# A two-layer hybrid backbone on eight cores: order of the first norms, of the value tiles, and the last scaling shared with GpSimd

## The chip, the cores and the metric

The kernel runs on the 8 cores of one Trainium2 chip. Each core works on one element of the batch and exchanges nothing with the others. The metric is the device time of the slowest core in microseconds (us). A core has TensorE (PE, with its weight loads as PEld), VectorE (DVE), ScalarE (ACT), GpSimd (POOL) and the queue engine SyncE (SP). Each runs its own list of instructions in order and waits on semaphores for the others.

## The reference, cut to what matters

```python
for l in range(2):                                   # x: 2048 latent tokens, h: 256 context tokens
    hx = modulate(rmsnorm(x, norm_mix[l]), sh1, sc1) # block 0 of the kernel is h, blocks 1 to 4 are x
    hc = modulate(rmsnorm(h, norm_mix[l]), csh1, csc1)
    ox, oc = token_mix(hx, hc, ...)  # retention | latent attention (softmax) | pooling, then one output matrix
    x = x + g1 * ox
    x = x + g2 * sq_relu_mlp(modulate(rmsnorm(x, norm_mlp[l]), sh2, sc2), w_ff1[l], w_ff2[l])
    if l == 0: h = the same two updates
return rmsnorm(x, norm_final)        # x * rsqrt(mean(x*x) + eps) * norm_final
```

`token_mix` projects the normed tokens to retention keys, values and pooling inputs, latent-attention queries and a compressed key/value, and so on. Retention needs a state after each tile of 128 tokens. The attention reads all 2304 tokens (18 tiles) as keys and values.

## The kernel before

Everything is feature-major: `X[:, c, t]` holds channel group c (8 groups of 128) of token t in f32, `H` the normed and shifted version in bf16. Tokens come in five blocks: block 0 has 256 context tokens, blocks 1 to 4 have 512 latent ones. Block 0 of `x` is loaded first, then 1, 2, 3, 4 by SP (`load_x`); GpSimd's queue loads the weights.

One layer has three phases, each a list of steps that every engine walks in the same order, skipping what is not its own: `mix_plan` (projections, retention, pooling), `attention_plan`, `mlp_plan`.

**Steps of a norm.** `G` (four per block): ScalarE squares two channel groups of X into `sqn`. `E`: TensorE sums them over partitions with a matrix of ones (eight products), ScalarE makes `rsn`, one over the root, by Ln and Exp. `P` (eight per block): VectorE makes `tmpn` = X times gain times `rsn` (line 1130), ScalarE adds the shift and writes `H`. There are two `tmpn`, two `rsn`, one `sqn`.

**Steps of the key stage**, a round for each block b: `k` (two key products over H of block b), `ks` (the half-swap for the rotary key, VectorE does the rotation), `vu` (values and pooling inputs, one per tile), and of the block before `kt` (transposes of keys) and `st` (retention states). `merge` deals the lists of a round evenly into each other. `("A", j)` is a matrix-vector product of the modulation; slices 4 and 5 of it lie in H of blocks 3 and 4 until then. `centre(0)` on VectorE makes the centred value weights behind the last `P` of block 1; `vu` needs them. TensorE's `k` of block b waits for the last H of block b.

In the list before, layer 0 begins with the norms of blocks 0 and 1 in full and the sums of block 2. Round 0 then has no norm work. Rounds 1 and 2 hold the eight `P` of block b+1, then the four `G` of block b+2, and end with `E` of b+2 and `A`. Round 3 holds the `P` of block 4.

**Pool weights.** Behind the states comes a stretch with the compressed keys (`c`, `cs`, `kp`, `ks2`) merged with `folded` (four products `wc` that fold the pool weights into the output weights; they need `WpT`, which VectorE makes from a matrix loaded on GpSimd's queue) and then `pool` of the first block.

**Value tiles.** `Vt` multiplies one tile of tokens with the value weights; even tiles are copied to `vaug` by VectorE (line 1305), odd ones by ScalarE. `K` are the keys of the attention, `w` the output products of the retention, which VectorE adds to X (line 468). The list of a layer's mix ends with the eight `w` of block 4 and then `Vt` 8 to 17. Late steps take PSUM banks 4 to 7 in turn. The attention begins with two queries `Q` (TensorE into bank 7, VectorE to `qTh`), then scores `S` of three tiles in banks 0 to 2 or 3 to 5, ScalarE's exponential into `PT`, products with the values `V` into bank 6. The first `S` waits for all `Vt` copies and for the ones that GpSimd sets in `vaug`.

**The end.** With the last MLP products (`f2`, updates of X at line 468) the final norm runs: `G`, `E` and for each block `F`, eight channels of X times `AFin` times `rsn` in one VectorE instruction into `ost` (line 1399, both tensors in SBUF), each followed by a store of 256 KB on SP's queue (line 1624), issued in the order of blocks and channels. `on_pool` says False, so all 32 are VectorE's and four `ost` buffers turn; GpSimd's loop for this work, two products for each channel (X times `rsn`, then times `AFin`), stands idle in the code.

## Time and profile before

| what | value |
|---|---|
| median of 3 runs | 2292.92 us (2290.29 to 2294.88) |
| profiled execution, own time | 2295.24 us |
| its span on the slowest core (core 0) | 2293.7 us |
| spans of the eight cores | 2281.0 to 2293.7 us |
| granted TensorE clock, by core | 0.954 to 0.957 |
| PE busy | 1978.8 us, 86% |
| DVE busy | 1191.4 us, 52% |
| ACT busy | 1118.3 us, 49% |
| POOL busy | 188.8 us, 8% |

Times inside the profile are counted from the span's start on core 0. A timeline row stands for a run of like instructions: start, length over all of them, engine, line, operation, output <- inputs, shapes, count, and in brackets how long the engine was idle before and what released it. The chain of work that ended last runs over PE for 70% of the span, over ACT for 10%, DVE 8%, issue 7% and DMA 4%.

### The profile page before, as it was taken

What the parts mean: (1) busy time and instruction counts of PE and PEld (TensorE: products, weight loads), DVE (VectorE), ACT (ScalarE), POOL (GpSimd) and SP (SyncE); (2) the same over time, 40 slices, a digit from 0 to 9 for tenths busy, and PEclk for the clock granted to TensorE, in tenths of its full rate; (3) what the DMA queues carried; (4) which work ended last, traced back from release to release, by engine and by line L of the source; (5) the groups of instructions that cost most, each with busy time, mean ns of one, the idle gap of its engine ahead of it and who ended that gap; (6) DMA issues with size and microseconds to landing.
All of it is one profiled execution on the core that took longest, in us unless ns stands there. A gap on an engine that the chain in (4) does not pass through costs nothing.

```text
span 2293.7 us, 40876 instructions; the slowest of 8 cores (2281.0 to 2293.7 us)
## 1 busy us (share of the span) xinstructions
PE 1978.8 (86%) x14524; PEld 999.4 (44%) x14778; DVE 1191.4 (52%) x2028; ACT 1118.3 (49%) x1374; POOL 188.8 (8%) x243
## 2 busy tenths in 40 slices
PE   1678878899987999999998877789988799999995
PEld 0234334555543454554553433345554344444442
DVE  1465566222235666656677655722213656655667
ACT  2544456989986211112137344589999721111123
POOL 1013131000000000000000122300000000000000
PEclk9989989999998999999999989899999899999998
DMA  9714112420062245454100321210002322222004
GB/s 174 169 33 75 28 34 53 73 41 2 2 91 39 44 56 84 65 74 74 19 10 10 54 54 38 58 20 2 2 2 38 56 37 38 37 37 37 1 1 147
DMA packets 85953, 109.42 MB, mean 48 GB/s; under 512 B 8128, under 2 KB 62912, under 8 KB 85504
## 3 DMA queue, kind: packets, MB, share of 16 engines
q0 software_dynamic: 67968, 71.05, 21.0%
q1 hardware_dynamic: 17792, 35.75, 4.9%
q8 instruction: 127, 2.08, 0.4%
q14 instruction: 66, 0.54, 0.1%
HBM read 169.18 MB, written 8.39 MB: 77 GB/s over the span
## 4 chain that ended last, share of the span: by engine, by line
PE 70%; ACT 10%; DVE 8%; issue 7%; DMA 4%; POOL 0%; DVEq 0%; ACTq 0%; POOLq 0%; SPq 0%
PE psS L524 52%; PE psO L524 8%; PE psT L524 6%; ACT PT L885 6%; PE psO L805 3%; DVE X L468 3%; DMA wadaA<-w_ada 2%; ACT sqn L885 1%; DVE tmpn L1130 1%; DMA WpTf<-wpoolT 1%; ACT H L885 1%; DVE tmp L1130 1%; DMA rope<-ropeP 1%; DVE psS L1101 1%; DMA wadaC<-w_ada 0%
## 5 line engine op out<-in xcount | busy, mean ns | idle before, releaser
L885 ACT ACTIVATE PT<-psS 128x1536 bf16<-128x1536 f32 (+1 forms) x392 | 532.9, 1479 | 51.6 <-PE psS L524 48.3
L468 DVE SCALAR_TENSOR_TENSOR X<-psS,modT,X 128x512 f32<-128x512 f32 (+1 forms) x581 | 406.8, 719 | 105.7 <-PE psS L524 85.8
L524 PE MATMUL psS<-H,W 128*128 128x512 bf16 (+1 forms) x1931 | 424.1, 373 | 25.1 <-ACT H L885 22.3
L885 ACT ACTIVATE rl<-psS 128x512 f32<-128x512 f32 (+1 forms) x246 | 141.0, 573 | 583.1 <-PE psS L524 577.6
L524 PE MATMUL psS<-h,W 128*128 128x512 bf16 (+1 forms) x1936 | 422.9, 367 | 2.4 <-issue 0.2
L524 PE MATMUL psS<-qTh,kTm 128*128 128x512 bf16 (+1 forms) x1065 | 293.6, 378 | 40.2 <-ACT PT L885 30.6
L1101 DVE TENSOR_TENSOR h<-rl 128x512 bf16<-128x512 f32 (+1 forms) x288 | 190.1, 661 | 257.9 <-ACT rl L885 257.7
L524 PEld LDWEIGHTS psS<-H,W 128*128 128x128 bf16 x1968 | 194.5, 99 | 240.5 <-issue 38.7
L524 PEld LDWEIGHTS psS<-h,W 128*128 128x128 bf16 x1976 | 192.6, 98 | 209.0 <-issue 1.6
L805 PEld LDWEIGHTS psO<-vaug,PT 128*128 128x128 bf16 x4640 | 188.9, 98 | 117.2 <-issue 46.4
L805 PE MATMUL psO<-vaug,PT 128*128 128x65 bf16 x4640 | 205.3, 194 | 18.9 <-DVE otok L1101 12.2
L1101 DVE TENSOR_TENSOR qTh<-psT,ropeQ 128x512 bf16<-128x512 f32 (+1 forms) x72 | 47.7, 662 | 267.0 <-PE psT L524 266.9
L524 PEld LDWEIGHTS psS<-qTh,kTm 128*128 128x128 bf16 x1168 | 87.8, 97 | 93.3 <-issue 47.3
L468 DVE SCALAR_TENSOR_TENSOR X<-psT,modT,X 128x512 f32<-128x512 f32 (+1 forms) x94 | 67.2, 714 | 81.6 <-PE psT L524 81.6
L468 DVE SCALAR_TENSOR_TENSOR X<-psO,modT,X 128x512 f32<-128x512 f32 (+1 forms) x117 | 84.0, 718 | 28.5 <-PE psO L524 25.0
L885 ACT ACTIVATE H<-tmpn,modT 128x512 bf16<-128x512 f32 (+1 forms) x80 | 53.4, 679 | 59.2 <-DVE tmpn L1130 56.6
L524 PE MATMUL psO<-H,W 128*128 128x512 bf16 (+1 forms) x329 | 77.6, 377 | 5.0 <-ACT H L885 3.4
L524 PE MATMUL psO<-h,W 128*128 128x512 bf16 (+1 forms) x320 | 78.8, 366 | 0.4
L885 ACT ACTIVATE sqn<-X 128x1024 bf16<-128x1024 f32 (+1 forms) x76 | 73.5, 1002 | 11.1 <-DMA X<-xT 5.7
L1524 POOL DMA_DIRECT2D W<-w_ff x16 | 14.1, 884 | 754.8 <-DVE qTh L1101 420.9
L524 PE MATMUL psS<-sqn,ones 128*128 128x512 bf16 (+1 forms) x131 | 38.2, 445 | 39.8 <-ACT sqn L885 39.4
L885 ACT ACTIVATE rl<-psO 128x512 f32<-128x512 f32 (+1 forms) x42 | 24.0, 572 | 97.4 <-PE psO L524 97.4
(282 smaller groups left out, 1951.9 us busy)
## 6 DMA issues: line engine op xcount, KB each, us to landing
W<-w_ff POOLq DMA_DIRECT2D x32, 1024.0 KB, 10.7
wadaB<-w_ada POOLq DMA_DIRECT2D x12, 1024.0 KB, 10.1
X<-xT SPq DMA_DIRECT2D x4, 2048.0 KB, 15.2
rope<-ropeR SPq DMA_DIRECT2D x16, 512.0 KB, 3.4
outT<-ost SPq DMA_DIRECT2D x32, 256.0 KB, 2.4
wadaC<-w_ada POOLq DMA_DIRECT2D x6, 1024.0 KB, 9.8
wadaA<-w_ada POOLq DMA_DIRECT2D x4, 1024.0 KB, 26.3
rope<-ropeP SPq DMA_DIRECT2D x8, 512.0 KB, 3.7
```

Of the source, the lines that this page charges most:

```text
L468: return e.scalar_tensor_tensor(out=X[:, oc, t0:t0 + n], in0=src, scalar=mod(l, gvi, oc, 1 if bi == 0 else 0), in1=X[:, oc, t0:t0 + n], op ...
L524: return e.matmul(out, lhsT, rhs, start=start, stop=stop)
L805: o = e.matmul(psO[:, qt * 65:(qt + 1) * 65], PT[c % 3][:, j, qt * 128:(qt + 1) * 128], vaug[:, kt, h, :], start=first and qt == 0 and j = ...
L885: return e.activation(out=out, in_=in_, func=func, **kw)
L1101: return e.tensor_tensor(out=out, in0=a, in1=b, op=op)
L1130: e.scalar_tensor_tensor(out=tmp[c % 2][:, 0:n], in0=X[:, c, t0:t0 + n], scalar=A[:, l, c, w:w + 1], in1=rsn[bi % 2][:, 0:n], op0=ALU.mult ...
L1524: e.dma_start(out=W1[g % 3][:, :, :], in_=w1[:, :, g * 512:(g + 1) * 512]).then_inc(*s.up("W1%d" % (g % 3), (l, g), 16))
```

## The change

Five edits.

1. Layer 0, norms: the list starts with the norm of block 0, the sums of block 1 and the first three `P` of block 1. Round 0 now holds the other five `P` of block 1 and the `G` of block 2 and ends with `E` of block 2. Rounds 1 and 2 hold first the `G` of block b+2, then the `P` of block b+1.
2. Layer 0: pooling of block 0 is merged ahead of the four `wc`; layer 1 keeps its order.
3. Value tiles 13 to 17 are merged with the eight `w` of block 4, and 8 to 12 come last.
4. The first `S` waits for the keys only (and `kpe` of block 4) and frees banks 0 to 2, the second frees 3 to 5; the waits for the value copies and the ones stand at the first `V`.
5. `on_pool` gives GpSimd the odd channels of blocks 1 to 3 and channels 3 and 7 of block 4: 14 of the 32. Each engine has four `ost` buffers. `rsn` is free again when both engines have read it.

```diff
     if l == 0:
-        out += norm_sums(0, "mix") + norm_parts(0, "mix") + norm_sums(1, "mix") + norm_parts(1, "mix") + norm_sums(2, "mix")
+        out += norm_sums(0, "mix") + norm_parts(0, "mix") + norm_sums(1, "mix")
...
         if l == 0:
-            nrm = norm_parts(b + 1, "mix") + [("G", b + 2, i, "mix") for i in range(4) if b < 3] if 1 <= b < 4 else []
+            nrm = [("G", b + 2, i, "mix") for i in range(4) if b < 3]
+            if b == 0:
+                out += norm_parts(1, "mix")[0:3]
+                nrm = norm_parts(1, "mix")[3:8] + nrm
+            elif b < 4:
+                nrm += norm_parts(b + 1, "mix")
...
-        if l == 0 and b in (1, 2):
-            out += [("E", b + 2, "mix"), ("A", 3 + b)]
+        if l == 0 and b < 3:
+            out += [("E", b + 2, "mix")] + ([("A", 3 + b)] if b else [])
...
-    out += merge(shared(2) + shared(3) + shared(4) + shared(5), folded + pool(qblocks[0]))
+    out += merge(shared(2) + shared(3) + shared(4) + shared(5), folded + pool(qblocks[0]) if l else pool(qblocks[0]) + folded)
...
-            out += [("w", b, oc) for oc in range(8)] + V[8:]
+            out += merge([("w", b, oc) for oc in range(8)], V[13:]) + V[8:13]
...
-        return False
+        return c % 2 == 1 if bi < 4 else c in (3, 7)
...
                     if c == 0:
-                        e.wait_ge(*s.at("act", ("Vt", l, NT - 1)))
-                        e.wait_ge(*s.at("dve", ("Vt", l, NT - 2)))
-                        e.wait_ge(*s.at("pool", ("vones", l)))
-                        for b in range(7):
+                        e.wait_ge(*s.at("act", ("K", l, 4, 7)))
+                        e.wait_ge(*s.at("pool", ("kpe", l, 4)))
+                    if c < 2:
+                        for b in range(3 * c, 3 * c + 3):
                             free(b)
...
+                    if c == 0:
+                        e.wait_ge(*s.at("act", ("Vt", l, 11)))
+                        e.wait_ge(*s.at("dve", ("Vt", l, 12)))
+                        e.wait_ge(*s.at("pool", ("vones", l)))
                     if first:
                         free(6)
...
                 e.wait_ge(*s.at("dve", last[k]))
+                if last[k][1][0] == "fin":
+                    e.wait_ge(*s.at("pool", last[k]))
...
-                    if c == 7:
+                    if c == 6:
                         s.up("dve", ("tf", ("fin", l), bi, 7), 0)
...
-        for k in range(4):
+        for k in range(8):
             e.wait_ge(*s.at("out%d" % k, tile_in[k]))
```

## Rows read from the trace of the kernel before

**Rows 1.** Timeline, PE, key rounds: start, length, engine, line, work, count, idle before.

```profile
82.38 1.89 PE L524 MATMUL psT<-H,Wk 128*128 128x512 bf16 x7
...
103.70 3.57 PE L524 MATMUL psS<-sqn,ones 128*128 128x512 bf16 x8 [5.44 <-ACT sqn L885]
...
108.34 2.00 PE L524 MATMUL psS<-H,Wk 128*128 128x512 bf16 x7 [0.24 <-ACT rsn L885]
...
131.38 3.57 PE L524 MATMUL psS<-sqn,ones 128*128 128x512 bf16 x8 [4.96 <-ACT sqn L885]
...
136.03 1.82 PE L524 MATMUL psT<-H,Wk 128*128 128x512 bf16 x7 [0.24 <-ACT rsn L885]
...
156.48 3.30 PE L524 MATMUL psT<-H,Wk 128*128 128x512 bf16 x8 [3.93 <-ACT H L885]
```

**Rows 2.** Timeline, DVE, the same stretch.

```profile
67.81 2.28 DVE L1148 TENSOR_REDUCE vmean<-Wstage 128x32 f32<-128x2048 f32 x1
...
70.48 2.77 DVE L1101 TENSOR_TENSOR Wvu<-Wstage,vmean 128x256 bf16<-128x256 f32 x8
...
97.89 0.28 DVE L1259 COPY Ub<-psS 128x128 f32<-128x128 f32 x1
...
127.05 0.28 DVE L1259 COPY Ub<-psS 128x128 f32<-128x128 f32 x1
```

**Rows 3.** Timeline, ACT: second pair of block 1's shifts, block 2's squares.

```profile
63.98 1.38 ACT L885 ACTIVATE H<-tmpn,modT 128x512 bf16<-128x512 f32 x2 [0.29 <-DVE tmpn L1130]
...
68.61 3.88 ACT L885 ACTIVATE sqn<-X 128x1024 bf16<-128x1024 f32 x4
```

**Rows 4.** POOL's issue of Wk, and its landing by tile.

```profile
52.39 0.88 POOL L1417 DMA_DIRECT2D Wk<-w_in_ext  x1 [46.07 <-DMA X<-xT]
...
DMA to landing us min/median/max: 14.2/14.2/14.2
```

**Rows 5.** Timelines of DVE and PE at the pool weights, layer 0.

```profile
185.40 0.48 DVE L1105 TENSOR_SCALAR WpT<-WpTf,psc 128x128 bf16<-128x128 f32 x2 [2.22 <-DMA WpTf<-wpoolT]
189.32 0.75 DVE L1267 SCALAR_TENSOR_TENSOR ckvn<-psS,kvn,rsc 128x512 bf16<-128x512 f32 x1 [3.44 <-ACT rsc L885]
...
186.13 0.38 PE L524 MATMUL psS<-Woutp,WpT 128*128 128x512 bf16 x1 [2.31 <-DVE WpT L1105]
```

**Rows 6.** Timelines of DVE and PE where the attention of layer 1 begins.

```profile
1495.62 0.69 DVE L1305 CAST vaug<-psO 128x512 bf16<-128x512 f32 x1
...
1498.11 0.93 PE L524 MATMUL psT<-cqn,Wuq 128*128 128x512 bf16 x2 [0.94 <-DVE qTh L1101]
```

**Rows 7.** Timelines, ACT and DVE, the last 50 us.

```profile
2243.21 0.63 ACT L885 ACTIVATE rsn<-rsn 128x512 f32<-128x512 f32 x1
...
2261.03 3.90 ACT L885 ACTIVATE sqn<-X 128x1024 bf16<-128x1024 f32 x4 [1.65 <-DVE X L468]
...
2269.63 0.63 ACT L885 ACTIVATE rsn<-rsn 128x512 f32<-128x512 f32 x1
...
2279.64 0.63 ACT L885 ACTIVATE rsn<-rsn 128x512 f32<-128x512 f32 x1
...
2276.79 2.73 DVE L1399 SCALAR_TENSOR_TENSOR ost<-X,AFin,rsn 128x512 f32<-128x512 f32 x4
...
2287.92 3.03 DVE L1399 SCALAR_TENSOR_TENSOR ost<-X,AFin,rsn 128x512 f32<-128x512 f32 x4 [0.35 <-DMA outT<-ost]
```

**Rows 8.** Stage view: busy us by engine (count), PE clock, DMA share, GB/s.

```profile
2288.00:2292.00 4.00, 0.00 (x0) 0.00 (x0) 2.82 (x4) 0.00 (x0) 0.00 (x0) 0.50 0.87 319
```

**Rows 9.** Groups, POOL by form: busy us, mean ns, idle before.

```profile
L1490 POOL TENSOR_TENSOR qd<-qT,tabQ 128x512 bf16<-128x512 bf16 x32 | 37.2, 1161 | 110.6 <-DVE qT L1101 107.2
```

**Rows 10.** Tile Sf, 90 to 170 us: min/median/max ns; and timelines around one.

```profile
L1469 POOL CAST Sf<-Sst x12: 295/614/621, 96.9 to 169.3; 128x128 bf16<-128x128 f32 x12
...
96.65 0.74 DVE L1130 SCALAR_TENSOR_TENSOR tmpn<-X,A,rsn 128x512 f32<-128x512 f32 x1
...
96.94 0.61 POOL L1469 CAST Sf<-Sst 128x128 bf16<-128x128 f32 x1 [12.72 <-DVE Ub L1259]
```

## The prediction

> **What bounds the kernel now.** I read the page first: PE is busy 86% of the span and carries 70% of the chain that ended last, so most of the 2293.7 us (attention and MLP) is bound by TensorE and ScalarE and none of the five edits touches it. Whatever is won or lost must lie where the chain leaves PE: at the two ends of the span and at the seams of a phase. I read the timelines there, engine by engine.
>
> In the key rounds of layer 0 TensorE starts the keys of block 1 at 82.38, of block 2 at 108.34, of block 3 at 136.03 and of block 4 at 156.48 [rows 1]: rounds of 26.0, 27.7 and 20.4 us. Rounds 1 and 2 end alike: VectorE is done with its list at 98.2 and 127.3 [rows 2], TensorE too, and then everyone waits for the four squares (5.44 and 4.96 us idle on PE), for eight sums of 3.57 us, for `A` and for the next root [rows 1]. Round 3 has no squares and is 6 to 7 us shorter.
>
> At the other end the last sixteen scalings run on VectorE from 2276.79 to 2290.95, with gaps in which it waits for stores to give back one of four buffers [rows 7]; the DMA engines are 87% busy there at 319 GB/s [rows 8]. That stretch is bound by the stores and only a little by VectorE.
>
> **The change part by part.** All times below are of the profiled execution (2295.24 us, span 2293.7); the median of the runs is 2.3 us less and I carry differences over to it unchanged.
>
> *Round 0 (edit 1).* TensorE now takes `k` of block 0 in the middle of block 1's shifts. Four of the eight shifts are done at 65.36 [rows 3]. The next thing on ScalarE is the copy of `k(0,0)`, and that product needs Wk, which lands at 52.39 + 14.2 = 66.6 [rows 4]. I give the product 1.8 us (one of twice the width took 1.89 back to back [rows 1], this one starts after idling), so ScalarE stands until 68.5 instead of going on, 3.1 us, and VectorE behind it, for it has two `tmpn`. Block 1's shifts end at about 71.9, not 68.6 [rows 3]. VectorE's `centre` starts behind the last `tmpn` and takes 67.81 to 73.25 = 5.4 us [rows 2], so now until 76.6. `vu(0,0)` waits for it, and three of block 2's squares stand behind its copy on ScalarE. TensorE had been idle, so I price this first `vu` at the 3.57 us that eight products cost after a wait [rows 1], done at 80.1; then ScalarE copies and squares (two squares 2.0, a copy 0.6, a square 1.0, by 3.88 for four [rows 3]) until 84.1; sums of block 2 until 86 (short) or 87.8 (3.57). Keys of block 1 then start at 86 to 88 against 82.38: a **loss of 4.6 us**, bounds 2 (if Wk or the centring cover less) and 7.
>
> *Rounds 1 and 2 (edit 1).* The squares now come first and the sums at the end of the round find them ready; what the next `k` waits for is the last H. So the round lasts as long as VectorE's list plus one shift (0.7, half of a pair in [rows 3]) plus what the squares put in front of it. VectorE's list took 98.2 - 82.4 = 15.8 and 127.3 - 108.3 = 19.0 [rows 1, 2]. The squares are 3.9 us on ScalarE, spread between the raw key copies on which VectorE's rotation waits, so they cost between 0 and 3.9; I take 1.5 to 1.8, since VectorE has key scalings to do meanwhile and the old ping-pong of shift and raw copy is gone. Round 1: 15.8 + 0.7 + 1.5 = 18 against 26.0, **gain 8.0** (5.6 to 9.5). Round 2: 19.0 + 0.7 + 1.8 = 21.5 against 27.7, **gain 6.2** (4.1 to 8.0); that is a little over the square-less round 3 of 20.4, as it should be. The sums and `A` (3.57 + 1.0) lie beside VectorE's last shifts. The moved steps' DMAs: block 4's x is issued behind `centre`, 3.4 us later, and is not needed before about 105; the two modulation slices still wait for block 3's x. Both stay hidden. After `k(3)` all that follows is relative to it, loads included, so the difference is carried to the end. Sum of edit 1: -4.6 + 8.0 + 6.2 = **9.6 us gained**, bounds 2.7 and 15.5.
>
> *Pool weights (edit 2).* TensorE waits 2.31 us at the first `wc` for `WpT` [rows 5], and the sums of the compressed keys stand behind it. With the pooling ahead, TensorE goes on; VectorE is still in front of WpT until 185.88, then waits 3.44 for a root that ScalarE could not make earlier [rows 5]. That root comes about 2 us earlier (the wait less the pooling products put before it). **Gain 2.0**, bounds 0 (if the next block's rotary table is what is late) and 2.3.
>
> *Values and scores (edits 3 and 4).* The first scores are not held by the values. In order stand: VectorE's last `vaug` cast, ending 1496.31 [rows 6], then the query products, `qTh` on VectorE, the second query (PE waits 0.94 for `qTh`, [rows 6]), then `S`. VectorE has eight `w` updates and five casts in either order, back to back, so its last cast ends when it did, and in layer 1 the last `Vt` takes bank 7 as before, which the first query needs. The waits that edit 4 removes are over by then. What is late next is the same query. In layer 0 bank 7 falls to a tile that ScalarE copies, so the query may start one cast (0.69, [rows 6]) earlier. The ones in `vaug` come one or two updates later, ahead of the first `V`. **Gain 0.5**, bounds 0 and 1.4.
>
> *Final scaling (edit 5).* GpSimd gets 14 channels, 28 products. No row shows a 128x512 f32 product on it; nearest is `qd`, 128x512 in bf16 with an f32 table, 1.161 us [rows 9]. I take 1.16 and about 0.1 to issue, a pitch of 1.27; the upper bound is twice that, 2.32, as the bytes double. Taken alone, 28 x 1.27 = 35.6 us from the first root at 2243.84 to about 2280; each block's part fits between the roots (2243.84, 2259.4, 2270.3, 2280.3 [rows 7]), block 4's two channels would end at 2285.4, the stores would bind and the end would come 2 us earlier than now.
>
> But the two engines get in each other's way. GpSimd's cast `Sf` takes 0.295 us at least and 0.614 in the median; the long ones are those that fall on a `tmpn` of VectorE, as at 96.94, ending just after VectorE's instruction that began at 96.65 [rows 10]. `tmpn` has the very form of the final scaling, two f32 tensors in SBUF. So I let each such instruction and each GpSimd product exclude the other. (The Trainium skill, "SBUF — State Buffer", Who interferes with whom, states it as a rule: a VectorE instruction with two SBUF inputs contends with a GpSimd one that reads SBUF, the later of them waiting out the other. By that rule offloading here buys little. The trace agrees, 0.61 against 0.295.) From 2243.84 VectorE has 18 scalings and 4 squarings of `rl` of about 0.7: 22 x 0.7 = 15.4; 35.6 + 15.4 = 51.0, so the last product ends at 2294.8 against 2290.95: **3.9 us lost**. Since GpSimd's idle moments absorb a little I take 3.5. In front of that nothing is won: VectorE drops four scalings (2.6 us) before block 3's update is done, which would let ScalarE's squares start up to 1.65 us earlier [rows 7], but its own scalings wait about as long for products in flight. Bounds of edit 5: 2.5 gained, 8 lost.
>
> Sum: -9.6 - 2.0 - 0.5 + 3.5 = **-8.6 us**: 2286.6 for a profiled execution like this one, 2292.9 - 8.6 = **2284.3** as a median.
>
> **The rivals.**
>
> A. *The engines do not exclude each other at the end.* For it: only `Sf`, a short cast, shows it, and no VectorE row is lengthened. Against it: the same instruction form. Then the end gains 2 instead of losing 3.5: 2292.9 - 9.6 - 2.0 - 0.5 - 2.0 = 2278.8.
>
> B. *The start wins little.* The squares put their full 3.9 into each round and the wait for Wk and the centred weights costs 7, so edit 1 stands at its lower bound of 2.7, and edit 2 gives 1: 2292.9 - 2.7 - 1.0 + 3.5 = 2292.7, no change. For it: ScalarE is in order and each `vu` copy now has squares around it. Against it: 10 us of plain waiting for squares go.
>
> C. *GpSimd's f32 products are the bound: slower.* Place: the last 50 us. At 2.32 plus issue and exclusion (15.4/28 = 0.55) the pitch is 3.0 and 28 of them end at 2243.84 + 84 = 2328, 37 us late; with 12 won before that gives 2318. It decides the sign from a pitch of (2290.95 + 12.1 - 2243.84)/28 = 2.1 on. SP makes it worse, as stores are issued in channel order behind GpSimd's. Against it: nothing says that f32 is slower than the f32 table product already in `qd`.
>
> **How the numbers follow.** Forecast 0.45, A 0.22, B 0.20, C 0.08, and 0.05 for a start that wins its upper bound with a kind end (2274). About 0.2%, 4.6 us, can be told from no change, so faster means under 2288.3. Forecast (but 0.02), A, the last and a quarter of B are faster: 0.75; the rest of B and 0.02 the same: 0.17; C slower: 0.08. The range of 2276 to 2292 leaves out C, the farthest of the last case and a part of B's upper half. The likeliest case alone has 2280 to 2288.
>
> **What would show it.** In the trace of after: keys of block 1 later, at 86 to 88, keys of blocks 2 and 3 at about 105 and 126.5; no wait for squares over 1 us in front of the sums of blocks 3 and 4, but a wait for H in front of `k`. TensorE's wait for WpT gone, the `ckvn` of block 1 2 us nearer to it. The first `S` of either layer as far behind VectorE's last cast as before. GpSimd's products at 1.1 to 1.3 us where VectorE is on PSUM work and at 1.8 or so beside scalings, the last one behind VectorE's last. Wrong it would be if `k(3)` came less than 5 us earlier, or if the stretch from the last update of X to the last store (2276.8 to 2293.7) grew by more than 8 us or shrank by over 3.

## The result and the profile after

| | before | after |
|---|---|---|
| median | 2294.73 us (20 runs) | 2281.76 us (20 runs) |
| ratio of undisturbed runs | | 0.9945, 95% interval 0.993 to 0.996 |
| profiled execution, own time | 2295.24 us | 2296.97 us |
| core 0: span, granted clock | 2293.7 us, 0.957 | 2278.5 us, 0.956 |

The change makes the kernel 12.6 us faster (0.0055 of 2294.73), interval 9 to 16. The forecast was 8.6 us faster, and 2284.3 us as a median. In the profiled execution of after, cores 4 to 7 ran disturbed, at granted clocks of 0.936 to 0.951, so every row of after below is of core 0, as those of before were:

```profile
core 0: 2278.5 us, clock 0.956
...
core 6: 2295.4 us, clock 0.951
...
die 0 (median of its cores): 2271.1 us, clock 0.958
die 1 (median of its cores): 2293.4 us, clock 0.942
```

**Key rounds.** Timeline of PE on core 0, after: start, length, engine, line, work, count, idle before. It answers [rows 1].

```profile
67.47 3.57 PE L529 MATMUL psS<-H,Wk 128*128 128x256 bf16 x16 [5.11 <-ACT H L894]
77.44 5.49 PE L529 MATMUL psS<-Wvu,H 128*128 128x512 bf16 x16 [6.41 <-DVE Wvu L1112]
85.17 1.89 PE L529 MATMUL psO<-sqn,ones 128*128 128x512 bf16 x8 [2.24 <-ACT sqn L894]
86.89 1.89 PE L529 MATMUL psT<-H,Wk 128*128 128x512 bf16 x7
...
99.50 1.89 PE L529 MATMUL psS<-sqn,ones 128*128 128x512 bf16 x8
104.57 2.60 PE L529 MATMUL psS<-H,Wk 128*128 128x512 bf16 x7 [2.40 <-ACT H L894]
...
120.92 1.90 PE L529 MATMUL psS<-sqn,ones 128*128 128x512 bf16 x8
125.99 3.19 PE L529 MATMUL psT<-H,Wk 128*128 128x512 bf16 x7 [2.39 <-ACT rsn L894]
...
147.81 3.57 PE L529 MATMUL psT<-H,Wk 128*128 128x512 bf16 x8 [3.93 <-ACT H L894]
```

The sums of blocks 3 and 4 (99.50, 120.92) have no bracket, and the keys wait 2.4 us for an H or a root: the 5 us waits of [rows 1] are gone. The sums also take 1.9 us instead of 3.57. Before, they came after TensorE had idled for 5 us and ran at a granted clock of 0.50 (103.7 to 107.3), which is 1.2 GHz; now TensorE was busy up to them and they run at 1.00 (99.5 to 101.4), which is 2.4 GHz. Rounds 1 and 2 last 104.57 - 86.89 = 17.7 and 125.99 - 104.57 = 21.4 us, against 26.0 and 27.7. Round 3 lasts 21.8, against 20.4.

What round 0 pays stands on ScalarE and VectorE. Timeline of ACT, core 0, after:

```profile
66.62 1.38 ACT L894 ACTIVATE H<-tmpn,modT 128x512 bf16<-128x512 f32 x2 [0.29 <-DVE tmpn L1141]
69.42 0.38 ACT L894 ACTIVATE kT<-psS 128x256 bf16<-128x256 f32 x1 [1.42 <-PE psS L529]
...
81.11 0.60 ACT L894 ACTIVATE vu<-psS 128x512 bf16<-128x512 f32 x1 [7.41 <-PE psS L529]
81.60 1.99 ACT L894 ACTIVATE sqn<-X 128x1024 bf16<-128x1024 f32 x2
```

Timeline of DVE, core 0, after:

```profile
71.85 2.28 DVE L1159 TENSOR_REDUCE vmean<-Wstage 128x32 f32<-128x2048 f32 x1
...
74.52 2.77 DVE L1112 TENSOR_TENSOR Wvu<-Wstage,vmean 128x256 bf16<-128x256 f32 x8
```

POOL's issue of Wk, after, and its landing by tile, as in [rows 4]:

```profile
55.03 0.88 POOL L1428 DMA_DIRECT2D Wk<-w_in_ext  x1 [48.66 <-DMA X<-xT]
...
DMA to landing us min/median/max: 12.1/12.1/12.1
```

ScalarE stands 1.42 us for the first product of block 0. That product waits for Wk: it lands at 55.03 + 12.1 = 67.1 and TensorE starts at 67.47. The bracket at 67.47 names an H of block 1, which the product does not read; but on all eight cores it starts 0.35 us behind the landing of Wk, while its distance to that H varies. Then ScalarE stands 7.41 us for `vu(0,0)`, which waits for the centring that ends at 77.29; three squares of block 2 stand behind its copy.

**A table by segment.** One core's rows can't tell small terms apart, so from the same timelines I read milestones on all eight cores and take medians (us). k1 to k4: start of the keys of blocks 1 to 4, from block 1's first square. px: first product of the folded pool weights with block 0. S0, S1: first scores of layers 0 and 1. root: end of the first final root. The last column is from all executions, not from the profile: the median span of the cores in those groups of four (0 to 3, 4 to 7) whose cores were all granted at least 0.95, less the same median of before in the same batch of runs (for after, which had no such batch, the before of e1 to e4, 2286.1).

| kernel | k1 | k2 | k3 | k4 | px - k4 | S0 - k4 | last update of X - root | end - last update | end - root | span, less before's |
|---|---|---|---|---|---|---|---|---|---|---|
| before | 30.1 | 55.5 | 83.2 | 103.9 | 44.6 | 215.7 | 32.9 | 16.6 | 49.5 | 0 |
| after | 33.3 | 51.2 | 71.8 | 93.9 | 45.0 | 213.0 | 31.5 | 18.0 | 49.1 | -14.8 |
| e1_norms | 33.5 | 51.0 | 71.4 | 93.4 | 45.8 | 216.9 | 32.9 | 17.5 | 50.5 | -9.6 |
| e2_no_gpsimd | 33.6 | 51.1 | 71.2 | 92.5 | 44.9 | 212.7 | 32.8 | 17.2 | 49.8 | -12.5 |
| e3_scaling | 29.6 | 55.3 | 83.0 | 103.4 | 44.8 | 215.3 | 31.5 | 17.9 | 49.1 | -1.3 |
| e4_seams | 29.7 | 55.5 | 83.2 | 103.5 | 44.2 | 213.8 | 32.8 | 16.9 | 49.8 | -3.4 |
| e5_psum_root | 33.5 | 51.0 | 71.2 | 92.7 | 44.7 | 214.3 | 31.9 | 16.1 | 47.6 | -13.7 |
| e6_values_behind | 30.4 | 47.8 | 69.0 | 91.0 | 44.5 | 212.6 | 31.5 | 18.0 | 49.1 | -15.5 |
| e7_eight_buffers | 34.1 | 51.8 | 71.3 | 93.1 | 45.0 | 214.2 | 32.9 | 14.6 | 47.4 | -12.4 |
| e8_waits_only | 29.9 | 55.5 | 83.1 | 103.7 | 45.0 | 216.4 | 32.9 | 16.6 | 49.6 | +0.6 |
| e9_vectore_eight | 30.4 | 47.8 | 69.0 | 91.0 | 44.2 | 212.2 | 32.7 | 14.4 | 47.0 | -18.1 |
| e10_split_root | 30.6 | 48.0 | 69.2 | 90.5 | 44.9 | 213.1 | 31.3 | 15.0 | 46.3 | -17.8 |
| e11_old_head | 30.0 | 47.5 | 67.8 | 89.1 | 44.8 | 214.3 | 30.6 | 18.1 | 48.8 | -16.8 |
| e12_pool_weights | 29.7 | 55.4 | 83.0 | 103.4 | 43.9 | 215.1 | 32.9 | 16.4 | 49.3 | -1.3 |

Single cores scatter about these medians: in before px - k4 goes from 43.3 to 47.6 and S0 - k4 from 214.9 to 219.0. In after, S0 - k4 is 211.9 to 215.7 on six cores and 230.8 and 232.9 on cores 4 and 5, the two with the lowest clock. The last column rests on 2 groups of four cores in e8 and e12, 6 in e7 and 10 to 34 in the others.

So 10.0 us are gained by k4, 2.7 between k4 and the first scores, 0.4 at the end. From S0 to S1 there are 1123.5 us before and 1124.3 after, from S1 to the root 741.3 and 741.9: nothing there but noise.

### The profile page after: what moved, and what is told of

The parts are those of the page before. It is cut to its first block, busy times and chain, and to the rows that moved or that the text cites. A ratio compares the mean times of both kernels' runs of the same rounds, so it can differ in the third digit from the quotient of the medians.

```text
span 2295.4 us, 40910 instructions; the slowest of 8 cores (2263.7 to 2295.4 us)
## 1 busy us (share of the span) xinstructions
PE 1991.5 (87%) x14524; PEld 1002.5 (44%) x14778; DVE 1193.7 (52%) x2014; ACT 1117.0 (49%) x1374; POOL 227.0 (10%) x271
## 3 DMA queue, kind: packets, MB, share of 16 engines
q0 software_dynamic: 67968, 71.05, 21.8%
## 4 chain that ended last, share of the span: by engine, by line
PE 70%; ACT 10%; DVE 8%; issue 7%; DMA 4%; POOL 0%; DVEq 0%; ACTq 0%; POOLq 0%; SPq 0%
PE psS L529 52%; PE psO L529 8%; PE psT L529 6%; ACT PT L894 6%; PE psO L814 3%; DVE X L473 2%; DMA wadaA<-w_ada 2%; DVE tmpn L1141 1%; ACT sqn L894 1%; ACT H L894 1%; DVE tmp L1141 1%; DVE psS L1112 1%; DMA X<-xT 1%; ACT rsc L894 0%; PE psT L532 0%
## 5 line engine op out<-in xcount | busy, mean ns | idle before, releaser
L894 ACT ACTIVATE PT<-psS 128x1536 bf16<-128x1536 f32 (+1 forms) x392 | 532.7, 1482 | 50.6 <-PE psS L529 47.5
L529 PE MATMUL psS<-H,W 128*128 128x512 bf16 (+1 forms) x1931 | 432.4, 378 | 25.2 <-ACT H L894 22.3
L529 PE MATMUL psS<-h,W 128*128 128x512 bf16 (+1 forms) x1936 | 433.0, 374 | 2.4
L529 PE MATMUL psS<-qTh,kTm 128*128 128x512 bf16 (+1 forms) x1065 | 293.8, 379 | 39.8 <-ACT PT L894 31.1
L529 PEld LDWEIGHTS psS<-h,W 128*128 128x128 bf16 x1976 | 195.0, 99 | 216.2 <-issue 34.9
L473 DVE SCALAR_TENSOR_TENSOR X<-psO,modT,X 128x512 f32<-128x512 f32 (+1 forms) x118 | 84.7, 718 | 29.7 <-PE psO L529 26.3
L1141 DVE SCALAR_TENSOR_TENSOR tmpn<-X,A,rsn 128x512 f32<-128x512 f32 (+1 forms) x80 | 54.3, 692 | 22.4 <-ACT rsn L894 15.9
```

The source lines that it names most:

```text
L473: return e.scalar_tensor_tensor(out=X[:, oc, t0:t0 + n], in0=src, scalar=mod(l, gvi, oc, 1 if bi == 0 else 0), in1=X[:, oc, t0:t0 + n], op ...
L529: return e.matmul(out, lhsT, rhs, start=start, stop=stop)
L894: return e.activation(out=out, in_=in_, func=func, **kw)
L1141: e.scalar_tensor_tensor(out=tmp[c % 2][:, 0:n], in0=X[:, c, t0:t0 + n], scalar=A[:, l, c, w:w + 1], in1=rsn[bi % 2][:, 0:n], op0=ALU.mult ...
```

## The experiments

### e1_norms: edit 1 alone

```diff
 # before, with only the list of layer 0's norms changed as in edit 1
```

> Edit 1 alone on the kernel before. Theory (the first rounds carry nearly all): 10 to 12 us faster, ratio 0.995 to 0.9955; from the first squares of block 1 to the keys of block 4 it takes 93 us instead of 104.5, in rounds of about 17.7, 21.4 and 21.8 us, and the last 50 us are as before. Rival (the end carries half of the gain): 5 to 6 us faster, ratio 0.9975.

Measured: ratio 0.9973 (0.9936 to 1.001), 2286.27 us. k4 comes at 93.4, 10.5 us earlier than before, S0 - k4 is 1.2 longer and the end 1.0. The whole gain by k4 belongs to edit 1. The rows leave -10.5 + 1.2 + 1.0 = -8.3 us, and the last column says -9.6; the wide interval of the time (-15 to +2) holds both and would also hold no change.

### e2_no_gpsimd: edits 1 to 4, the last scaling on VectorE

```diff
-        return c % 2 == 1 if bi < 4 else c in (3, 7)
+        return False
```

> Edits 1 to 4, the final scaling left on VectorE with four buffers. Theory (sharing the scaling is worth about 1 us, since the two engines exclude each other): 13 to 15 us faster than before, within 2 us of the full change; the stretch from the first root of the final norm to the end of the span is 49.9 us as before against 48.8 with the sharing. Rival (sharing carries 4 us or more): 8 to 10 us faster than before only. Forecast of the prediction (sharing loses 3.5): 16 us faster.

Measured: 0.9956 (0.9925 to 0.9987), 2284.68 us. Without the sharing the kernel is no faster than with it (0.9945; -12.5 against -14.8 in the last column). The end takes 49.8 us against 49.1 with the sharing. The 3.5 us that the forecast had the sharing lose are not there.

### e3_scaling: edit 5 alone

```diff
-        return False
+        return c % 2 == 1 if bi < 4 else c in (3, 7)
...
+                if last[k][1][0] == "fin":
+                    e.wait_ge(*s.at("pool", last[k]))
```

> Edit 5 alone. Theory: 0 to 2 us faster, ratio 0.999 to 1.000, not to be told from no change; VectorE's scalings 0.74 where GpSimd is idle and 1.5 beside its products. Rival (sharing carries a part): 4 us faster. Prediction: 3.5 us slower.

Measured: 0.9979 (0.9944 to 1.0015), 2293.69 us: no change that can be told. The table says where the two halves go: the last update of X comes 1.4 us earlier, the stretch behind it is 1.3 longer. Both read the same in the full change, so edit 5 is a gain in front and a loss behind.

The answer for the tile `ost` in after, core 0 (duration in ns, minimum/median/maximum):

```profile
L1410 DVE SCALAR_TENSOR_TENSOR ost<-X,AFin,rsn x18: 735/1521/1849, 2236.8 to 2274.3; 128x512 f32<-128x512 f32 x18
L1579 POOL TENSOR_TENSOR ost<-X,rsn x14: 1268/1706/1734, 2229.8 to 2270.6; 128x512 f32<-128x512 f32 x14
L1583 POOL TENSOR_TENSOR ost<-ost,AFin x14: 1039/1302/1357, 2231.2 to 2272.5; 128x512 f32<-128x512 f32 x14
```

The same instruction of VectorE takes 0.74 us or twice that, GpSimd's two products 1.27 or 1.71 and 1.04 or 1.30. The timelines tell when. DVE, core 0, after:

```profile
2259.55 1.61 DVE L473 SCALAR_TENSOR_TENSOR X<-psS,modT,X 128x512 f32<-128x512 f32 x2 [0.54 <-PE psS L529]
2261.09 13.91 DVE L1410 SCALAR_TENSOR_TENSOR ost<-X,AFin,rsn 128x512 f32<-128x512 f32 x10
```

POOL, core 0, after, the same stretch:

```profile
2256.47 1.27 POOL L1579 TENSOR_TENSOR ost<-X,rsn 128x512 f32<-128x512 f32 x1
2257.88 1.04 POOL L1583 TENSOR_TENSOR ost<-ost,AFin 128x512 f32<-128x512 f32 x1
...
2261.29 1.71 POOL L1579 TENSOR_TENSOR ost<-X,rsn 128x512 f32<-128x512 f32 x1
2263.15 1.30 POOL L1583 TENSOR_TENSOR ost<-ost,AFin 128x512 f32<-128x512 f32 x1
2264.41 1.71 POOL L1579 TENSOR_TENSOR ost<-X,rsn 128x512 f32<-128x512 f32 x1
...
2272.49 1.30 POOL L1583 TENSOR_TENSOR ost<-ost,AFin 128x512 f32<-128x512 f32 x1
```

While VectorE waits for TensorE or adds a tile from PSUM (up to 2261), GpSimd's products are short. From 2261.09 on, VectorE scales without a pause, and both engines are long. There a GpSimd channel takes 2264.41 - 2261.29 = 3.12 us, and VectorE 1.39 (13.91 / 10) a channel. Together that is 1/3.12 + 1/1.39 = 1.04 channels in a us, or 0.96 us a channel. VectorE undisturbed makes one in 0.66 (2.73 for four in [rows 7], with 0.74 for the first). While they overlap, two engines are slower than the one that is not disturbed.

### e4_seams: edits 2, 3 and 4

```diff
+    out += merge(..., folded + pool(qblocks[0]) if l else pool(qblocks[0]) + folded)
...
+            out += merge([("w", b, oc) for oc in range(8)], V[13:]) + V[8:13]
```

> Edits 2, 3 and 4 together, without 1 and 5. Theory: the pool weights give 2 us, the value tiles 1.4 in layer 0 and 0.7 in layer 1, in all 3 to 4 us, ratio 0.9983. The prediction had 2.5. Rival (a later wait takes it back): 0 to 1 us.

Measured: ratio 1.0032 (0.9996 to 1.0068), an interval that holds no change; by the time this is a miss, as both edits were to win. But S0 - k4 is 1.9 us shorter on the median core, and the end only 0.3 longer. What each execution's cores took settles it. The time is that of the slowest core, and in four of the seven executions behind the ratio two cores were granted only 0.939 to 0.948 and took 2301.3 to 2314.1 us, while the other six stayed at 2292.0 or less. In the groups of four cores that were all granted 0.95 or more the median core takes 2282.7 us, against 2286.1 in before: 3.4 us less, as the theory had it. The forecast had 2.5 for the three edits.

### e12_pool_weights: edit 2 alone

```diff
-    out += merge(shared(2) + ..., folded + pool(qblocks[0]))
+    out += merge(shared(2) + ..., folded + pool(qblocks[0]) if l else pool(qblocks[0]) + folded)
```

> Edit 2 alone. Theory: TensorE's wait of 2.3 us for the pool weights goes; from the landing of the pool matrix to the ckvn of block 1 on VectorE 1.1 us instead of 3.9, and from the keys of block 4 to the first output product of the pooling 2 us less than the 44.7 of before. Rival (the rotary table of the last block is late then): no change there.

Measured: 2291.93 us in one execution; px - k4 43.9 against 44.6, and S0 - k4 0.6 shorter. That is little against the scatter of the cores. In the kernels that have edit 1, the stretch from k4 to the first update of X in the last block's steps (S0 - k4 less 26.5 us, less 25.1 where edit 3 is in) is 1.2 to 3.3 shorter with edit 2 than in e1 (190.4). Timeline of DVE, core 0, after, for [rows 5]:

```profile
174.91 0.47 DVE L1116 TENSOR_SCALAR WpT<-WpTf,psc 128x128 bf16<-128x128 f32 x2
178.88 0.75 DVE L1278 SCALAR_TENSOR_TENSOR ckvn<-psS,kvn,rsc 128x512 bf16<-128x512 f32 x1 [3.49 <-ACT rsc L894]
```

and of PE, the same stretch:

```profile
181.71 0.38 PE L529 MATMUL psS<-Woutp,WpT 128*128 128x512 bf16 x1
...
192.81 0.38 PE L529 MATMUL psO<-mixP,Wc 128*128 128x256 bf16 x2 [1.52 <-ACT Wc L894]
```

TensorE's wait for `WpT` is gone (no bracket at 181.71, against 2.31 in [rows 5]), and that `ckvn` stands 31.1 us behind k4 instead of 32.8. The folded weights, which come later now, are what px waits for (1.52 for `Wc`). That wait is not new in size, for px stood as long in before:

```profile
203.29 0.38 PE L524 MATMUL psO<-mixP,Wc 128*128 128x256 bf16 x2 [1.44 <-DVE kpe L1101]
```

The 2.31 us are those of core 0. TensorE's wait for `WpT` in before is 0.14 to 3.74 us over the eight cores, 1.42 in the median, and `ckvn` comes 1.1 us earlier in e12 by the medians (29.9 behind k4 against 31.0).

### e8_waits_only: edit 4 alone, value tiles in the old order

```diff
                     if c == 0:
-                        e.wait_ge(*s.at("act", ("Vt", l, NT - 1)))
-                        e.wait_ge(*s.at("dve", ("Vt", l, NT - 2)))
-                        e.wait_ge(*s.at("pool", ("vones", l)))
-                        for b in range(7):
+                        e.wait_ge(*s.at("act", ("K", l, 4, 7)))
+                        e.wait_ge(*s.at("pool", ("kpe", l, 4)))
+                    if c < 2:
+                        for b in range(3 * c, 3 * c + 3):
                             free(b)
```

> The kernel before with edit 4 alone: the first scores wait for the keys, not for the values, whose order is as it was. Theory (the query, behind VectorE's last cast, is what is late): from VectorE's last update of X by block 4's products to the first scores nothing changes in either layer, within 0.2 us. Rival (the waits cost): 0.7 us or more earlier.

Measured: 2296.28 us in one execution. From VectorE's last cast to the first `S`, core 0: 3.11 us before, 2.58 with edit 4 alone, 1.88 in after; in layer 1 3.70, 3.18 and 3.04. PE timeline of e8:

```profile
374.19 0.38 PE L524 MATMUL psT<-cqn,Wuq 128*128 128x256 bf16 x2 [0.68 <-DVE qTh L1105]
374.87 0.38 PE L524 MATMUL psS<-qTh,kTm 128*128 128x256 bf16 x2 [0.31 <-issue]
```

and of after, the same place:

```profile
362.80 0.38 PE L529 MATMUL psT<-cqn,Wuq 128*128 128x256 bf16 x2 [0.68 <-DVE qTh L1112]
363.49 0.38 PE L529 MATMUL psS<-qTh,kTm 128*128 128x256 bf16 x2 [0.31 <-issue]
```

Before, the same `S` stood idle 0.84 us. The last product of the value tiles had been over for 3 us (369.01 + 0.38), so nothing that the removed waits waited for was late, and still 0.5 us goes in each layer, on every core. In front of the first `S` stood ten waits, now five: that a wait which is met already has a price on TensorE is what is left to explain it; no run changes their number alone to show it. In the time of the one execution it can't be seen (2296.28 us; before 2296.78 in the same batch, as median). The other 0.7 in layer 0 is the query going one cast (0.69) earlier.

### e5_psum_root: the full change, VectorE reads the root from PSUM

```diff
-                    e.scalar_tensor_tensor(out=ost[k][:, 0:n], in0=X[:, c, t0:t0 + n], scalar=AFin[:, c:c + 1],
-                                           in1=rsn[bi % 2][:, 0:n], ...)
+                    e.scalar_tensor_tensor(out=ost[k][:, 0:n], in0=root(bi), scalar=AFin[:, c:c + 1],
+                                           in1=X[:, c, t0:t0 + n], ...)
```

ScalarE writes the root a second time, into a PSUM bank.

> The full change, and ScalarE writes the final root a second time into a PSUM bank, from which VectorE reads it, so that its scaling has one tensor in SBUF and one in PSUM instead of two in SBUF; GpSimd still reads SBUF. Theory (two SBUF tensors on VectorE are what excludes GpSimd): VectorE's scaling takes 0.75 everywhere instead of 1.5, GpSimd's products 1.27 and 1.04 instead of 1.7 and 1.3, and from the first root to the end it is 1 to 2 us less than with the full change (48.8), the stores being the bound then. Rival (GpSimd slows VectorE whatever it reads, or PSUM costs the same): durations stay at 1.5 and 1.7, the end where it was.

Measured: 0.9941 (0.9925 to 0.9957). Tile `ost`, core 0, e5:

```profile
L1587 POOL TENSOR_TENSOR ost<-X,rsn x14: 1261/1268/1722, 2222.2 to 2259.8; 128x512 f32<-128x512 f32 x14
L1591 POOL TENSOR_TENSOR ost<-ost,AFin x14: 1039/1040/1302, 2223.6 to 2261.2; 128x512 f32<-128x512 f32 x14
L1418 DVE SCALAR_TENSOR_TENSOR ost<-psT,AFin,X x14: 736/748/752, 2228.6 to 2264.0; 128x512 f32<-128x512 f32 x14
...
  DMA outT<-ost: 3.3, 4
```

With one operand out of SBUF the long durations are gone on both engines, at the same work. So the contention is about VectorE's second tensor in SBUF. (The Trainium skill, "SBUF — State Buffer", Who interferes with whom, has a VectorE instruction with at most one SBUF input, outside its two-port performance modes, not contend with GpSimd; the trace agrees, 0.748 and 1.27 against 1.52 and 1.71.) The end is 1.5 us shorter than in after (47.6 against 49.1); what ends VectorE's idle time now is stores giving back one of four buffers, 3.3 us.

### e7_eight_buffers: edits 1 to 4, VectorE alone with eight buffers

```diff
-            k_ = 4 * p_ + made[p_] % 4
+            k_ = made[p_] % 8
```

> Edits 1 to 4, all scalings on VectorE, but eight output buffers instead of four. Theory (the last 17 us are bound by the stores): from the last update of X to the end 16 us instead of 16.8, VectorE's ten waits for stores gone but the last store landing nearly as late. Rival (the buffers are the bound): 14 us or less.

Measured: 0.9941 (0.9922 to 0.996). The stretch behind the last update is 14.6 us, against 17.2 in e2 with four buffers. The sixteen last scalings run without one wait. Timeline of DVE, core 0, e7:

```profile
2255.13 10.68 DVE L1408 SCALAR_TENSOR_TENSOR ost<-X,AFin,rsn 128x512 f32<-128x512 f32 x16
```

Stage view of e7, core 0 (busy us of PE, PEld, DVE, ACT and POOL with counts, PE clock, DMA share, GB/s):

```profile
2259.00:2263.00 4.00, 0.00 (x0) 0.00 (x0) 4.00 (x7) 0.00 (x0) 0.00 (x0) 0.68 1.05 396
2263.00:2267.00 4.00, 0.00 (x0) 0.00 (x0) 2.81 (x5) 0.00 (x0) 0.00 (x0) 0.50 1.06 383
```

The stores move 383 to 396 GB/s where [rows 8] had 319. The stage that I had called bound by the stores was bound by the number of stores in flight, that is by the four buffers. By the rows of the end that change of one line is worth 2.4 us (49.8 to 47.4) and the second engine 0.7 (49.8 to 49.1). Over the whole kernel e7 doesn't show it: 0.9941 against 0.9945, and -12.4 against e2's -12.5 in the last column, with a stretch from k4 to S0, which the buffers don't touch, that is 1.5 us longer than in e2.

### e6_values_behind: the full change, block 0's values behind the sums of block 2

```diff
-        main += [("vu", b, tb) for tb in tiles_of(b)]
+        vus = [("vu", b, tb) for tb in tiles_of(b)]
+        if l or b:
+            main += vus
...
-            out += [("E", b + 2, "mix")] + ([("A", 3 + b)] if b else [])
+            out += [("E", b + 2, "mix")] + ([("A", 3 + b)] if b else vus)
```

> The full change, with the two value tiles of block 0 behind the sums of block 2 instead of in front of three of its squares. Theory (three squares stand behind the copies of these tiles, which stand behind the centred weights): sums of block 2 start about 23 us behind the first square of block 1 instead of 30.5, keys of block 1 at 30 instead of 33, and the 3 us are kept to the end: 3 us less than the full change. Rival (round 1 is then bound by TensorE or ScalarE, which takes it back): keys of block 2 where they were, at 50.

Measured: 0.9927 (0.9914 to 0.994). ACT timeline of e6, core 0:

```profile
73.22 1.99 ACT L896 ACTIVATE sqn<-X 128x1024 bf16<-128x1024 f32 x2
75.12 0.36 ACT L896 ACTIVATE kT<-psS 128x256 bf16<-128x256 f32 x1
75.38 1.99 ACT L896 ACTIVATE sqn<-X 128x1024 bf16<-128x1024 f32 x2
```

The four squares are done at 77.4, not held by the copy of `vu(0,0)`. k1 is 30.4 (after 33.3, before 30.1) and the 2.9 us are kept: k4 is 91.0 against 93.9. Nearly all of round 0's loss was the values' wait for the centred weights, with the squares behind it. The time agrees in sign, but the interval overlaps that of the full change (0.993 to 0.996).

### e11_old_head: the full change, the head and round 0 of before

```diff
-        out += norm_sums(0, "mix") + norm_parts(0, "mix") + norm_sums(1, "mix")
+        out += norm_sums(0, "mix") + ... + norm_sums(1, "mix") + norm_parts(1, "mix") + norm_sums(2, "mix")
...
-                out += norm_parts(1, "mix")[0:3]
-                nrm = norm_parts(1, "mix")[3:8] + nrm
+                nrm = []
```

> The full change, but the head of the list and round 0 as before: block 1 and the sums of block 2 ahead of the first keys; squares first only in rounds 1 and 2. Theory (round 0's reorder loses what waiting for Wk and the centred weights costs, rounds 1 and 2 carry the gain): keys of block 1 at 30 behind the first square of block 1 instead of 33, keys of block 4 at 90.5 instead of 93.5, 3 us less than the full change. Rival (the early keys also shorten later rounds): keys of block 4 at 93 or later.

Measured: 0.9933 (0.992 to 0.9946). k1 is 30.0 and k4 89.1, 4.8 us before the full change and the earliest of all. So all of edit 1's gain is in rounds 1 and 2, and the work on round 0 only takes some back: the 3.3 at k1. The other 1.5 (rounds 1 to 3 are 59.1 us against 60.6) is the granted clock in round 3, where on six of e11's eight cores the first key product ran at 1.00, against one of eight in after; the next part shows it. By the last column e11 is 2.0 us ahead of after; the intervals of the two times overlap.

### e9_vectore_eight and e10_split_root: towards a better version

e9 is edits 1 to 4, e6's move, and all scalings on VectorE with eight buffers. e10 is the full change with e6's move and the root in PSUM; GpSimd takes the odd channels of blocks 1 and 2 only, and blocks 3 and 4 turn all eight buffers on VectorE.

```diff
-        return c % 2 == 1 if bi < 4 else c in (3, 7)
+        return False                       # e9
+        return c % 2 == 1 and bi < 3       # e10
```

> Edits 1 to 4, the value tiles of block 0 behind the sums of block 2, and the final scaling on VectorE alone with eight buffers. Theory (buffers, not a second engine, are what the end wants; the gains of the first rounds and of the end add): keys of block 4 at 91 us behind the first square of block 1, first root to end 47.5; ratio 0.992, 3 to 4 us less than the full change. Rival (the ends trade off against each other): as the full change, 0.9945.

> As the run with VectorE alone and eight buffers, but GpSimd takes the odd channels of blocks 1 and 2, VectorE reads the root from PSUM, and blocks 3 and 4 are VectorE's alone with all eight buffers. Theory (GpSimd helps only ahead of the last update of X, where VectorE is late, and free of exclusion it costs nothing): last update 31.5 behind the first root instead of 32.8, the end 14.6 behind it, 46.1 in all, ratio 0.9915. Rival (stores of blocks 1 and 2 in channel order, or the second root on ScalarE, hold it): 47.5 as without GpSimd.

Measured: e9 0.9927 (0.9914 to 0.994), e10 0.9941 (0.9919 to 0.9964). The end takes 47.0 and 46.3 us. So where it is kept out of VectorE's way GpSimd brings 0.7 us at the end, which neither the time nor the last column (-17.8 against -18.1) shows. e9, with a median of 2278.19 against 2293.15, needs no second engine; its rows are 2.9 us better than after's at k4 and 2.1 at the end, and the last column has it 3.3 ahead, but the intervals of the two times overlap (0.993 to 0.994). e6 and e9 differ in the final scaling alone, shared with four buffers each or on VectorE with eight: 49.1 against 47.0 us for the end, -15.5 against -18.1 in the last column, the same ratio. e11's head with eight buffers was not run.

## Why the forecast came out as it did

**Edit 1, -9.6 forecast, -10.0 at k4.** That the squares can hide behind VectorE's list was the right reading of [rows 1, 2], and rounds 1 and 2 are as worked out: 17.7 and 21.4 us against 18 and 21.5. That the sum is so near is partly luck. By the table round 0 loses 3.2 us and not 4.6, and round 3, which was to stay as it was, loses 1.4: two misses that cancel.

Round 0: the order of the waits was right, Wk, then the centring, then the values with the squares behind them; e6 shows that without this the loss goes. Two terms were mis-sized. The first is Wk. I had it land 14.2 us after its issue, as on core 0 of before, and ScalarE stand 3.1 us. It took 12.1 on core 0 of after, and ScalarE stood 1.42 (2.5 on the median core, 3.56 at most), so the centring ended 22.7 us behind the first square (77.29, square at 54.64; 23.6 on the median core) and not 24.6. One core's landing is no price: in before the eight took 12.1 to 15.3 us. The second is the sums of block 2, which I put half-way between 1.9 and 3.57; they took 1.89 (85.17 in the rows above), at a granted clock of 1.00. That the keys of block 1 start at 86.89, inside the 86 to 88 of the forecast, is luck: the first square came at 54.64 in this execution and at 52.00 in that of before.

Round 3 is 21.8 us (22.1 by the table) where 20.4 was forecast, a term that I did not have. DVE's first rotation product of the round, before and after, and the stage of the first key product, before and after (busy us of PE, PEld, DVE, ACT and POOL with counts, PE clock, DMA share, GB/s):

```profile
138.71 0.69 DVE L1101 TENSOR_TENSOR t<-psT,rope 128x512 f32<-128x512 f32 x1 [2.65 <-ACT raw L885]
...
130.05 0.69 DVE L1112 TENSOR_TENSOR t<-psT,rope 128x512 f32<-128x512 f32 x1 [5.46 <-ACT raw L894]
...
136.00:137.90 1.90, 1.88 (x10) 0.95 (x10) 0.06 (x1) 0.46 (x1) 0.00 (x0) 0.92 0.03 9
...
126.00:129.20 3.20, 3.20 (x10) 1.24 (x10) 0.00 (x0) 0.62 (x1) 0.00 (x0) 0.52 0.00 0
```

From there to the keys of block 4 it is 17.8 us in both (156.48 - 138.71 and 147.81 - 130.05), and so it is on every core of all fourteen kernels. So what is longer is the first key product itself: 1.82 us at 136.03 in [rows 1], 3.19 at 125.99 now. Before, TensorE came to it from the sums with 0.24 us of idling and the clock was 0.92; now the sums are hidden, TensorE idles 2.39 us in front of it, and the granted clock is 0.52, the level of 1.2 GHz. On seven of the eight cores of after it ran at 0.51 to 0.58 and took 3.0 to 3.5 us; on core 2 it kept 1.00 after an idle time of 1.98 and took 1.89. So the price of taking the squares out of TensorE's way is a wait in front of the keys and, on most cores, the lower clock behind it.

**Edit 2, -2.0 forecast, -0.6 alone.** `WpT`'s wait goes and `ckvn` is 1.8 us nearer on core 0, as forecast. The term was mis-sized: the wait of 2.31 us was core 0's, and the median core of before has 1.42 to lose. Of the 1.1 us gained at `ckvn` 0.7 are left at px, which now waits for the folding that was moved behind (1.52 for `Wc`). With edit 1 in place the stretch came out 1.2 to 3.3 shorter; kernels whose lists agree up to there differ by 1.6 us (S0 - k4 212.7 in e2, 214.3 in e5), so no more can be said.

**Edits 3 and 4, -0.5 forecast, -2.0 in rows.** From the first update of X in the last block's steps to S0 the median core takes 26.5 us before, 25.1 in e4 and in after; layer 1 gains 0.7 on core 0 (3.70 to 3.04 from the last cast). The query one cast earlier (0.7) I had. The failed step is "the waits that edit 4 removes are over by then", so free: e8 shows 0.5 us in each layer. My upper bound of 1.4 left that out.

**Edit 5, +3.5 forecast, -0.4 (-1.3 alone, by the last column).** Here rival A's result is nearer than the forecast's, but its reason is wrong: the engines do get in each other's way, just as the forecast said from [rows 10]. Three steps failed. (1) Full exclusion: I added 15.4 us of VectorE to 35.6 of GpSimd. In one stretch of 3.12 us GpSimd has 1.27 + 1.04 of own work and VectorE 3.12 / 1.39 = 2.2 scalings of 0.66, together 3.8, so a fifth of the 3.12 us has both at work. (The Trainium skill, "SBUF — State Buffer", Who interferes with whom, which I had followed, has two SBUF inputs of VectorE contend with GpSimd's reads: right. The prediction took it as the whole of one instruction waiting out the other: here the measurement decides, 3.8 us of work in 3.12.) GpSimd's last product ends at 2273.79, 44.1 us behind the root (ends at 2229.66), not 51.0, and ahead of VectorE's last at 2275.0, where the forecast had it behind. (2) "In front of that nothing is won": block 3's squares start 15.75 us behind the first root (2245.41) against 17.19 in [rows 7], for VectorE has fewer scalings in front, and the updates of X follow 1.4 earlier. (3) "Bound by the stores and only a little by VectorE": e7 shows that the four buffers were the bound. After has none of VectorE's waits for stores (13.91 us without a bracket): at 1.39 us a scaling its four buffers are always back in time, and GpSimd has four of its own, so much of the contention is paid out of time that was waited before. The base against which I weighed the sharing, 14.2 us for sixteen scalings, was itself a queue; by VectorE alone with eight buffers it is 10.7. The ACT timeline of after, core 0, for step (2):

```profile
2229.03 0.63 ACT L894 ACTIVATE rsn<-rsn 128x512 f32<-128x512 f32 x1
...
2245.41 3.90 ACT L894 ACTIVATE sqn<-X 128x1024 bf16<-128x1024 f32 x4 [0.21 <-DVE X L473]
...
2263.93 0.63 ACT L894 ACTIVATE rsn<-rsn 128x512 f32<-128x512 f32 x1
```

The last root follows the first by 34.9 us, before by 36.4.

**The sum.** By rows: -10.0, some -1.3 by edit 2 in this company, -2.0 by edits 3 and 4, -0.4: -13.7, and the time says -12.6 (-9 to -16). In the last column the parts alone, e1, e4 and e3, add up to -14.3, and the whole is -14.8. The forecast was 4 us short. Term by term it missed 0.4 by edit 1 and 1.5 by edits 3 and 4 on the one side, 0.7 by edit 2 on the other, and 3.9 by edit 5, whose sign it had wrong; that the time still fell near it is because edit 1, where the cause was right, is three quarters of the whole. Rival B (the start wins little) and C (a pitch of 2.1 or more on GpSimd) fall: the loaded pitch of one product is 3.12 / 2 = 1.56.

**Left open.** Why S0 - k4 is 1.2 us longer with edit 1 alone (all of it is there at px, 45.8 against 44.6) and shorter than the parts' sum with all (213.0, and 212.2 in e9). What decides on which cores the clock falls in front of the keys of block 3. Whether a wait that is met is what cost the 0.5 us in front of the first scores.

## What to carry to other kernels

Before giving a second engine part of an elementwise tail, look at what the first one waits for there: if stores give its buffers back late, count the buffers first: here four more of them were one line of code and took 2.4 us off the end, the second engine 0.7. If the second engine still comes in, move one operand of the first out of SBUF, or both may be slower together than one alone. In a list where engines walk in order, put the long-lead work (squares) at the front of a round and its consumer at the end, and look for the one copy in front of it that waits for something unrelated. And when a wait or a DMA landing goes into a sum, read it on all cores first: two terms here were priced from core 0 alone, and the cores differ by 3 us.

## What the runs showed of the hardware

- VectorE (X, `rsn` in SBUF) beside GpSimd (`tensor_tensor`): 0.74 becomes 1.52 us and 1.27 and 1.04 become 1.71 and 1.30; with `rsn` in PSUM all three keep their short time.
- GpSimd's product of two full 128x512 f32 tensors takes 1.27 us, that with a per-channel factor 1.04. The nearest row of before, bf16 with an f32 table, was 1.16 [rows 9].
- TensorE stood about 0.5 us less before the first scores when ten waits in front of them, all met before, became five.
- With eight buffers in turn the stores moved 396 GB/s on one core in a 4 us window; with four they moved 319, and a store landed in 3.0 instead of 2.4 us in the median.
- TensorE's key product of eight 128x512 matmuls behind 1.6 to 2.4 us of idling took 3.0 to 3.5 us at a granted clock of 0.51 to 0.58 on seven cores of after, and 1.89 at 1.00 on one. In before, behind at most 0.24 us, it took 1.67 to 2.22 at 0.84 to 1.00.
- The landing of Wk took 12.1 to 15.3 us from its issue over the cores of before, 12.1 to 15.0 in after.
- The stretch from S0 to S1 takes one of a few values, core by core, in the same kernel: in before about 1120.4, 1123.6 or 1126.9 us. Steps of 3.4 us in one stretch are noise under every comparison here.
